# A transformer layer on eight cores: pooling sums, key transposes and late gate products in another order

**Trace summary.** How to read it: one execution, slowest core, us unless ns; L and a number is a source line. 1 busy time by engine, 2 the same in 40 slices (tenths; PEclk the granted TensorE clock), 3 DMA queues, 4 the chain that set the end, 5 groups by cost and what they waited for, 6 DMA issues and landing times.

```text
span 811.5 us, 14345 instructions; the slowest of 8 cores (806.3 to 811.5 us)
## 1 busy us (share of the span) xinstructions
PE 736.8 (91%) x4740; PEld 419.6 (52%) x4740; DVE 472.7 (58%) x716; ACT 362.1 (45%) x620; POOL 224.7 (28%) x248
## 2 busy tenths in 40 slices
PE   0566999988789999999898989999999999999997
PEld 0333555555445555565575455666555555544443
DVE  3155563478736656553535689888888888311112
ACT  3165455875464445422453655655665655100000
POOL 4124402500100010016242533344433344233320
PEclk9968999998899999999999999999999999999999
DMA  9999552498595875239629624722222222213111
GB/s 187 167 258 258 162 102 52 70 101 141 86 165 100 152 117 96 47 73 235 148 35 217 124 55 81 128 53 53 53 53 53 53 40 53 52 52 104 65 65 65
DMA packets 31146, 84.65 MB, mean 104 GB/s; under 512 B 7010, under 2 KB 16610, under 8 KB 25444
## 3 DMA queue, kind: packets, MB, share of 16 engines
q0 software_dynamic: 18432, 70.85, 46.8%
q1 hardware_dynamic: 12644, 12.89, 5.0%
HBM read 128.89 MB, written 10.49 MB: 172 GB/s over the span
## 4 chain that ended last, share of the span: by engine, by line
PE 78%; issue 5%; DMA 5%; DVE 5%; ACT 5%; POOL 2%; DVEq 0%; ACTq 0%; POOLq 0%
PE ps L845 17%; PE ps L864 14%; PE ps L849 9%; PE ps L756 6%; DMA sb_xin_b<-xp 5%; PE ps L782 4%; PE ps L769 3%; PE ps L808 3%; PE ps L645 2%; PE ps L720 2%; PE ps L623 2%; PE ps L634 2%; PE ps L735 2%; PE ps L609 2%; PE ps L699 2%
## 5 line engine op out<-in xcount | busy, mean ns | idle before, releaser
L1058 DVE SCALAR_TENSOR_TENSOR sb_tab<-ps,sb_cvec,sb_tab 128x510 f32<-128x510 f32 (+1 forms) x264 | 196.5, 749 | 30.6 <-ACT sb_tab L1042 12.1
L845 PE MATMUL ps<-sb_hT_p,sb_ring 128*128 128x512 bf16 x704 | 155.9, 379 | 0.3 <-DVE sb_tab L1058 0.3
L1042 ACT ACTIVATE sb_tab<-ps,sb_cvec 128x512 f32<-128x512 f32 x132 | 102.6, 779 | 94.3 <-PE ps L845 61.3
L514 POOL TENSOR_TENSOR sb_actT<-sb_tab 128x512 bf16<-128x512 f32 x66 | 83.9, 1271 | 147.8 <-ACT sb_tab L1023 147.8
L864 PE MATMUL ps<-sb_ring,sb_actT 128*128 128x512 bf16 x528 | 114.1, 379 | 0.0
L845 PEld LDWEIGHTS ps<-sb_hT_p,sb_ring 128*128 128x128 bf16 x704 | 68.6, 98 | 78.9 <-issue 0.8
L864 PEld LDWEIGHTS ps<-sb_ring,sb_actT 128*128 128x128 bf16 x528 | 51.7, 98 | 62.1
L849 PE MATMUL ps<-sb_hT_s,sb_ring 128*128 128x258 bf16 x704 | 81.0, 273 | 1.0 <-DVE sb_tab L1058 1.0
L849 PEld LDWEIGHTS ps<-sb_hT_s,sb_ring 128*128 128x128 bf16 x704 | 68.3, 97 | 14.7 <-issue 1.3
L1050 DVE TENSOR_TENSOR sb_ybuf<-ps,sb_GF 128x512 f32<-128x512 f32 x24 | 16.6, 692 | 93.3 <-PE ps L864 93.3
L966 ACT ACTIVATE sb_PT<-ps 128x514 bf16<-128x514 f32 (+1 forms) x72 | 44.3, 616 | 56.4 <-PE ps L720 55.8
(11 more groups left out here) (190 smaller groups left out, 1034.1 us busy)
## 6 DMA issues: line engine op xcount, KB each, us to landing
sb_ring<-w_mod POOLq DMA_DIRECT2D x12, 1024.0 KB, 12.0
sb_ring<-w_in POOLq DMA_DIRECT2D x11, 1024.0 KB, 16.5
sb_ring<-w_up POOLq DMA_DIRECT2D x11, 1024.0 KB, 10.0
sb_ring<-w_pn POOLq DMA_DIRECT2D x4, 1024.0 KB, 11.5
sb_xres_p<-xp POOLq DMA_DIRECT2D x8, 512.0 KB, 10.9
sb_ring<-w_down POOLq DMA_DIRECT2D x4, 1024.0 KB, 8.1
yp<-sb_ybuf SPq DMA_DIRECT2D x16, 256.0 KB, 2.0
sb_EB<-eb POOLq DMA_DIRECT2D x4, 708.0 KB, 12.3
```

The costliest lines, as they stand in the source:

```text
L514: e.tensor_tensor(out=dst, in0=tab[:, s, 0, :], in1=tab[:, s, 1, :], op=ALU.mult).then_inc(*inc("act.T", k))
L845: i = e.matmul(ps[:, b, :], lhsT=r[:, kc, o0:o0 + 128], rhs=hT_p[:, kc, t * 512:(t + 1) * 512], start=kc == 0, stop=kc == 7)
L1042: e.activation(out=dst, in_=src, func=AF.Identity, scale=cvc[:, ch, 1:2], bias=cvc[:, ch, 3:4]).then_inc(*inc("cv.%s0" % nm, k))
L1058: return e.scalar_tensor_tensor(out=out, in0=a, scalar=s, in1=b, op0=op0, op1=op1)
```

**Timings so far.**

- median of 3 runs: 813.01 us (811.39 to 813.94)
- the profiled execution: 813.03 us, span of its slowest core 811.5 us
- TensorE busy: 736.8 us (91%)
- VectorE busy: 472.7 us (58%)
- ScalarE busy: 362.1 us (45%)
- GpSimd busy: 224.7 us (28%)

**Task.**

```python
def _pool_mixer(p, w_pool, s_pool):
    ...
    for gi, w in enumerate(POOL_WINDOWS):            # windows 2, 4, 8, 16
        ...
        groups.append((seg[:, hi] - seg[:, lo]) / cnt - pf[:, :, sl])
    pooled = jnp.stack(groups, axis=2).astype(p.dtype)
    mixed = jnp.einsum("blgc,gcd->blgd", pooled, w_pool).reshape(B, L, D_POOL)
    return mixed * s_pool

def _merge(pool_out, na_out, gp, gn, w_pool_proj, w_na_proj, w_o):
    a = pool_out @ w_pool_proj
    b = na_out @ w_na_proj
    return (jax.nn.sigmoid(gp) * a + jax.nn.sigmoid(gn) * b) @ w_o

def _layer(x, cond, attend, ...):
    h = _modulated_norm(x, norm_mix_g, sa, ca)
    p, q, k, v, gp, gn = _mixer_inputs(h, w_in, q_norm_g, k_norm_g)   # q, k: RMS norm per head
    na = attend(q, k, v)
    pool = _pool_mixer(p, pool_w, pool_scale)
    x = x + ga * _merge(pool, na, gp, gn, w_pool_proj, w_na_proj, w_o)
    h = _modulated_norm(x, norm_ffn_g, sf, cf)
    x = x + gf * _conv_ffn(h, w_up, ffn_conv_w, ffn_conv_b, w_down)
    return x, k, v
```

**Patch.** In `kv_plan` the steps `K(7)` and `KR(6)` stand behind `K3(1)`, `V(0)`, `KE(1)`. The transposed keys rotate over two PSUM banks (5, 6) in place of one, and the squares over four buffers in place of three. In `q_plan` a `MOD` step stands right behind the third `S` of each round, a pooling step is placed as soon as its projection is in the list (one a step in rounds 0 and 1, two in rounds 2 and 3), and the last projection stands behind the last `PV` but one. In `s_plan` the group maps are split: `X` does the context's half and waits for the context's sums only, `XS` does the latent half and stands in merge groups 1 and 2; one pooling step per attention step in place of two; the last products are no longer mixed with the last divisions. In `late_plan` and `ffn_plan` steps are in another order, and the three bank pairs of the merge rotate from the other end.

```diff
@@ _kv_plan
-    ... + X(8) + K(5) + KR(4) + K(6) + X(9) + KR(5) + K(7) + KR(6)
-    out += K3(1) + V(0) + KE(1) + KR(7) + N(10) + K3(2) + V(1) + KE(2) + ...
+    ... + X(8) + K(5) + KR(4) + K(6) + X(9) + KR(5) + K3(1) + V(0) + KE(1) + K(7) + KR(6)
+    out += KR(7) + N(10) + K3(2) + V(1) + KE(2) + ...
@@ _q_plan
             out.append(("S", (j, b)))
+            if b == 2:
+                out.append(("MOD", 6 + j))
...
-            if j == 3 or b % 2:
+            last = (j, b) == (3, 3)
+            if (j == 3 or b % 2) and not last:
                 out.append(proj.pop(0))
             if j == 3:
                 out.append(("CK", b))
-            elif b == 2:
-                out.append(("MOD", 6 + j))
-            if j == 3 and b == 2:
-                out.append(("MOD", 9))
             if done:
                 out.append(("PV", done))
             done = (j, b)
-            if j == 1 and b == 3 or j >= 2:
-                out += chain[:2]
-                chain = chain[2:]
+            if last:
+                out.append(proj.pop(0))
+            for _ in range(2 if j >= 2 else 1):
+                kind, g = chain[0][1][0:2]
+                if ("PP", (g, 1)) in out if kind == "p" else ("PS", g) in out:
+                    out.append(chain.pop(0))
@@ _sample_plan
-    dense += pieces("B", 0, 0) + pieces("D", 0, 0) + pieces("C", 0, 0) + pieces("B", 0, 1) + [("X", 0)] + pieces("D", 0, 1) + [("X", 1), ("X", 2)] + pieces("C", 0, 1)
-    dense += [("X", 3)] + pieces("A", 0, 0) + pieces("A", 0, 1)
+    dense += pieces("B", 0, 0) + [("X", 0)] + pieces("D", 0, 0) + [("X", 1)] + pieces("C", 0, 0) + pieces("B", 0, 1) + [("X", 2)] + pieces("D", 0, 1) + [("X", 3)] + pieces("C", 0, 1)
+    dense += pieces("A", 0, 0) + pieces("A", 0, 1)
     for oc in range(1, 8):
-        if oc in (2, 3):
-            dense.append(("ROW", oc - 2))
         for t in range(2):
-            dense += [s for m in "BDAC" for s in pieces(m, oc, t)]
+            for m in "BDAC":
+                dense += pieces(m, oc, t)
+                if m == "D" and oc < 3:
+                    dense.append(("XS", 2 * oc + t - 2))
+            if t == 0 and oc in (2, 3):
+                dense.append(("ROW", oc - 2))
...
-        out += chain[:2]
-        chain = chain[2:]
+        out += chain[:1]
+        chain = chain[1:]
...
-    while dense or div:
-        out += dense[:3] + div[:1]
-        dense, div = dense[3:], div[1:]
+    out += dense + div
@@ _late_plan
-    out = S(0, "BDAC") + S(1, "BD") + [("U", "g10")] + S(1, "AC") + [("WO", 0), ("WO", 1)] + ...
-    out += S(2, "BD") + [("NQ", 3)] + R(0, 3) + NX(0) + S(2, "A") + NX(1) + S(2, "C") + NX(2) + S(3, "BD") + NX(3) + [("U", "g11"), ("T2", (0, 0)), ("T2", (0, 1))] + S(3, "AC") + ...
+    out = S(0, "BD") + S(1, "BD") + [("U", "g10")] + S(0, "AC") + S(1, "AC") + [("WO", 0), ("WO", 1)] + ...
+    out += S(2, "BD") + [("NQ", 3)] + S(2, "AC") + R(0, 3) + NX(0) + S(3, "B") + NX(1) + S(3, "D") + [("U", "g11")] + NX(2) + S(3, "A") + NX(3) + S(3, "C") + [("U", "pn1"), ("T2", (0, 0)), ("T2", (0, 1)), ("WO", 4), ...
@@ banks
+    k3=one(5, 6)
-    trip=[(0, 1), (2, 3), (4, 5)]
+    trip=[(4, 5), (2, 3), (0, 1)]
@@ pe_engine
             elif step == "K3":
-                b = take("x5", ("K3", c), (KT_by(c), c))
+                b = take("k3", ("K3", c), (KT_by(c), c))
...
-            elif step == "X":
-                e.wait_ge(*at("pool.out", ("p", k)))
-                e.wait_ge(*at("pool.out", ("s", k)))
+            elif step in ("X", "XS"):
+                e.wait_ge(*at("pool.out", ("p" if step == "X" else "s", k)))
                 e.wait_ge(*at("tables2"))
-                for t in range(4):
+                for t in ((0, 1) if step == "X" else (2, 3)):
@@ act_engine
             elif step == "K":
                 e.wait_ge(*at("K.mm", c))
-                if c >= 3:
-                    e.wait_ge(*at("K.g", c - 3))
+                if c >= 4:
+                    e.wait_ge(*at("K.g", c - 4))
```

More of the change, by code:

```diff
@@ L76, in _kv_plan @@
     out += N(4) + K(0) + N(5) + R(4, 5) + X(4, 5) + K(1) + N(6, 7) + R(6, 7) + X(6, 7) + KR(0) + T(1, 0, 1, 2, 3) + K(2) + TE(1, 0, 1) + KR(1) + TE(1, 2, 3)
-    out += K(3) + KR(2) + KH(1, 0) + K3(0) + KH(1, 1) + N(8) + KR(3) + KE(0) + N(9) + K(4) + R(8, 9) + X(8) + K(5) + KR(4) + K(6) + X(9) + KR(5) + K(7) + KR(6)
-    out += K3(1) + V(0) + KE(1) + KR(7) + N(10) + K3(2) + V(1) + KE(2) + N(11) + R(10, 11) + K3(3) + X(10) + V(2) + KE(3) + K3(4) + V(3) + KE(4) + T(2, 0) + TE(2, 0) + X(11)
+    out += K(3) + KR(2) + KH(1, 0) + K3(0) + KH(1, 1) + N(8) + KR(3) + KE(0) + N(9) + K(4) + R(8, 9) + X(8) + K(5) + KR(4) + K(6) + X(9) + KR(5) + K3(1) + V(0) + KE(1) + K(7) + KR(6)
+    out += KR(7) + N(10) + K3(2) + V(1) + KE(2) + N(11) + R(10, 11) + K3(3) + X(10) + V(2) + KE(3) + K3(4) + V(3) + KE(4) + T(2, 0) + TE(2, 0) + X(11)
     out += N(12) + K3(5) + V(4) + KE(5) + T(2, 1) + TE(2, 1) + N(13) + K3(6) + V(5) + R(12, 13) + KE(6) + T(2, 2) + TE(2, 2) + X(12) + K3(7) + V(6) + KE(7) + T(2, 3) + TE(2, 3) + X(13) + V(7)
@@ L137, in _step_width @@
     return sum(n for _, _, _, n in TILES[t][k][2])
-COST = {"PB": 2, "PD": 2, "PA": 2, "PC": 2, "MB": 2, "MD": 2, "MA": 2, "MC": 2, "X": 3, "ROW": 8}
+COST = {"PB": 2, "PD": 2, "PA": 2, "PC": 2, "MB": 2, "MD": 2, "MA": 2, "MC": 2, "X": 2, "XS": 1, "ROW": 8}
 def _sample_plan(chain):
@@ L193, in _late_plan @@
     R = lambda a, b: [("NR", (a, b))]
[L194 to L197, removed]
+    out = S(0, "BD") + S(1, "BD") + [("U", "g10")] + S(0, "AC") + S(1, "AC") + [("WO", 0), ("WO", 1)] + [("U", "res%d" % t) for t in range(4, 8)] + [("NQ", 0), ("WO", 2), ("NQ", 1), ("WO", 3), ("NQ", 2)]
+    out += S(2, "BD") + [("NQ", 3)] + S(2, "AC") + R(0, 3) + NX(0) + S(3, "B") + NX(1) + S(3, "D") + [("U", "g11")] + NX(2) + S(3, "A") + NX(3) + S(3, "C") + [("U", "pn1"), ("T2", (0, 0)), ("T2", (0, 1)), ("WO", 4), ("T2", (0, 2)), ("WO", 5), ("T2", (0, 3))]
+    out += S(4, "BD") + [("NQ", 4), ("WO", 6), ("NQ", 5)] + S(4, "AC") + [("WO", 7), ("NQ", 6)] + S(5, "BD") + [("U", "up0"), ("NQ", 7)] + [("U", "res%d" % t) for t in range(8, 12)] + S(5, "AC") + R(4, 7) + NX(4)
+    out += S(6, "B") + NX(5) + S(6, "D") + NX(6) + S(6, "A") + NX(7) + S(6, "C") + [("T2", (1, 0))] + S(7, "B") + [("T2", (1, 1))] + S(7, "D") + [("T2", (1, 2))] + S(7, "AC") + [("T2", (1, 3)), ("U", "up1"), ("WO", 12), ("U", "up2"), ("WO", 8), ("NQ", 12)] + R(12, 12) + NX(12)
     for k in range(8, 12):
@@ L203, in _ffn_plan @@
 def _ffn_plan():
-    out = [("F", (0, 0)), ("F", (0, 1)), ("TH", 0), ("F", (1, 0)), ("T2", (2, 0)), ("T2", (2, 1)), ("F", (1, 1)), ("T2", (2, 2)), ("T2", (2, 3)),
+    out = [("F", (0, 0)), ("F", (0, 1)), ("T2", (2, 0)), ("F", (1, 0)), ("T2", (2, 1)), ("T2", (2, 2)), ("F", (1, 1)), ("T2", (2, 3)), ("TH", 0),
            ("F", (2, 0)), ("F", (0, 2)), ("F", (1, 2)), ("ROW", 0), ("ROW", 1), ("F", (2, 1)), ("F", (2, 2))]
@@ L272, in _write_program @@
     kf3, vf3 = sb("kf3", [128, 8, 2, 64], F32, R0_ + 16384), sb("vf3", [128, 8, 2, 64], F32, R0_ + 20480)
+    sqf3 = sb("sqf3", [128, 512], F32, Z + 51744)
     sqf, kb = sb("sqf", [128, 3, 512], F32, W + 61440), sb("kb", [128, 2, 512], BF16, Z + 45568)
@@ L294, in _write_program @@
     one = lambda *bs: [(b,) for b in bs]
-    banks = Turns(mod=one(0, 1, 4, 5), t0=one(4, 5, 6, 7), main1=one(0, 1, 2, 3, 4), x5=one(5), tr=one(6, 7),
+    banks = Turns(mod=one(0, 1, 4, 5), t0=one(4, 5, 6, 7), main1=one(0, 1, 2, 3, 4), x5=one(5), k3=one(5, 6), tr=one(6, 7),
                   Q=one(2, 1, 0), R=one(6), PP=one(3), PS=[(0, 1), (2, 3)], S=[(4, 5)], O1=one(7), O2=[(6, 7)],
-                  main=one(0, 1, 2, 3), pair=[(0, 1), (2, 3)], trip=[(0, 1), (2, 3), (4, 5)],
+                  main=one(0, 1, 2, 3), pair=[(0, 1), (2, 3)], trip=[(4, 5), (2, 3), (0, 1)],
                   uPa=one(0, 2), uPg=one(1, 3), uSa=[(4, 5)], uSg=[(6, 7)], dn=one(0, 1, 2, 3, 4, 5, 6, 7))
@@ L334, in _write_program @@
     KT_by = lambda c: ("K.KT.act", "K.KT.dve")[c % 2]
+    sqk = lambda c: sqf3[:, :] if c % 4 == 3 else sqf[:, c % 4, :]
     kfq = lambda q: kf3[:, :, :, :] if q == 3 else kf[:, q, :, :, :]
@@ L403, in pool_engine @@
                         e.wait_ge(*at(*f))
-                e.tensor_tensor(out=kfc(c), in0=h8(sqf[:, c % 3, :]), in1=gkb.unsqueeze(1).broadcast_to([128, 8, 64]), op=ALU.mult).then_inc(*inc("K.g", c))
+                e.tensor_tensor(out=kfc(c), in0=h8(sqk(c)), in1=gkb.unsqueeze(1).broadcast_to([128, 8, 64]), op=ALU.mult).then_inc(*inc("K.g", c))
                 e.wait_ge(*at("K.g", c))
@@ L902, in act_engine @@
                 e.wait_ge(*at("K.mm", c))
-                if c >= 3:
-                    e.wait_ge(*at("K.g", c - 3))
-                e.activation(out=sqf[:, c % 3, :], in_=ps[:, bank[("K", c)], :], func=AF.Square, scale=0.125).then_inc(*inc("K.sq", c))
+                if c >= 4:
+                    e.wait_ge(*at("K.g", c - 4))
```

(6 more changed lines are left out.)

**Estimate beforehand.** TensorE, busy for 91% of the span, was taken to bound the kernel. Terms of 6, 6, 2 and 3 us sum to 17 us, less some 3 us: 799 us, 8 times in 10 between 790 and 808 us.

**After the run.** Faster: a run takes 1.0% less time than it did.

The changed kernel takes 803.62 us (median of 20 runs) against 812.62 us of the kernel before in the same series. The ratio is 0.9895, with a 95% interval from 0.9883 to 0.9907: 1.1% faster. In some executions the cores of one die show a lower granted clock and a longer time; every ratio here is worked out without these slow runs, while the medians of a series take all of its runs in.

A forecast was written before the change was run, and what follows sets the result against it.

The forecast's parts named there:

- The four terms of the sum: Forecast gains: key stage 6 us, query stage 6 us, context's group maps 2 us, late merge 3 us; together 17 us.
- That TensorE bounds the kernel and only the time before 500 us can be won: Whole kernel: TensorE is busy for 91% of the span and never waits from 500 us on.
- The key stage, 6 us forecast: Transposed keys: second bank and earlier eviction take away most of TensorE's 7.4 us wait and part of the low clock: 6 us.
- The query stage, 6 us forecast: 180 to 220 us: moving about three of eight pooling sums out of round 2 wins under half of 15.7 us: 6 us.
- the early sums: Slower side: sums in rounds 0 and 1 delay the queries' scaling; with exposed late-merge products, 817 us; slower: 0.07.
- the low clock at 6.8 us: Query stage, 180 to 220 us: a granted clock of 0.83 over 40 us is worth 6.8 us, beside 8.9 us idle.
- The group maps, 2 us forecast: Head of the stage after the queries: the context's group maps no longer wait for the latent sums: 2 us.
- The late merge, 3 us forecast: Late merge: TensorE waits twice 1.8 us for VectorE's products; gates of two groups ahead of them win 3 us.
- The discount of 3 us: Whole kernel: some 3 us taken off the 17 us sum for gains that a later wait takes back.

**Why the prediction was right in direction and range, and where its steps failed.**

The prediction was 799 us, a gain of 14 us after 3 us of discount; measured were 803.62 us and 9.0 us. That lies in the range of 790 to 808. The four terms of the sum were 17 us, and the stretches that they name gave 9.9 us: two terms were far too large, and the other two came near by luck, for reasons that were not the forecast ones. The discount of 3 us brought the total nearer.

**What made the kernel faster.** TensorE, busy for 91% of the span, waits less for VectorE and ScalarE to read its products, and runs less often at the lower clock behind such waits, in four stretches that together are 10 us shorter by TensorE's own marks (medians of eight cores). The largest is the latent attention with the group maps, 135.0 to 131.95 us: with the maps put back into bundles of four products, and everything else as changed, it took 135.0 us again and the kernel 806.61 us, 2.0 us more than a kernel with halved maps on the same chip. The query stage gave 2.5 us (71.85 to 69.35), the late merge 2.5 us (105.7 to 103.2), the key stage 1.85 us (63.05 to 61.20). With the late merge and what goes with it in the old order the kernel took 806.03 us, with the query stage's old order 806.38 us.

**That TensorE bounds the kernel and only the time before 500 us can be won** was right. No core of the kernel before shows a wait of TensorE behind 500 us, and the channel sub-layer took 352.2 us before and 352.0 after.

**The key stage, 6 us forecast, 1.85 measured.** This is the first step that failed. It said that a second PSUM bank and an earlier eviction of the transposed keys would take away most of TensorE's wait of 7.4 us. The wait for the keys by VectorE did fall to 1.7 us. But the second bank, number 6, was not free: the normalisation transposes take turns in banks 6 and 7 in the same stretch. The key transposes now waited 2.9 us for the normalised tokens to be read, and the normalisation transposes 1.4 us for the keys. I had read which engine TensorE waited for, not who else owned the new bank. With the two kinds kept in banks of their own the stage took 57.95 us, 5.1 below the kernel before, and the kernel 798.98 us: most of the 6 us was there. (Of that kernel's time some 2.75 us more were won in the query stage, where nothing had been altered, by the clock of most cores.) What the fourth buffer of squares and the two moved key steps give was not tested by itself. The Trainium skill's page "Perfetto Trace Analysis", under Matmul Optimizations, advises to bring all eight PSUM banks into use; this case agrees only in part: with the added bank shared with another kind of product the stage was 1.85 us shorter, and with the kinds kept apart 5.1 us.

**The query stage, 6 us forecast, 2.5 measured.** This is the second step that failed, by a term that the sum left out. Its mechanism was right: VectorE's pooling sums stood ahead of the queries' scaling. Spreading them over the earlier rounds, with the last projection one place later, was worth 6.95 us in this stage: with the modulation products alone put back it took 64.9 us, and with this whole list in its old order 71.85. What was missed is the change's other edit in this list. It puts the modulation products right behind the score products, where their bank is not yet empty: TensorE waited 1.08, 1.08 and 1.44 us for VectorE's copy of a pooling projection, and on most cores the clock fell behind it. From the first context score product to the first cache transpose core 3 took 52.9 us with them there and 47.5 us with them put back; 1.3 us of that were idle time and 4.1 us the lower clock. With the products put back alone the kernel took 799.66 us. The prediction named the early sums as the danger; they did no harm, and the cost came from a move that it did not weigh. The prediction also priced the low clock at 6.8 us, over all 40 us from 180 to 220 us; over the 31.1 us in which TensorE was busy it is 5.3 us. The Trainium skill's page "PSUM — Partial Sum Buffer", under Engine vs sequencer instructions, says that VectorE's queue is strictly first in, first out. The trace agrees: the copy that empties the bank takes 0.68 us and runs right behind a query's scaling of 0.75 us, which had itself waited 0.83 us for ScalarE.

**The group maps, 2 us forecast, 3.05 measured, for another reason.** The prediction had the maps waiting for the latent sums. They did not: with the wait put back alone the stage took 132.4 us, and the kernel 804.6 us. That step of the prediction was wrong, and its term near the measured one by luck. What held TensorE was the eviction of four products in a row by ScalarE, 2.1 us for 0.8 us of products, on a rotation of four banks: in the trace of before a gate product waited 0.82 us for it and the next maps 0.82 and 0.20 us. A branch product placed right behind the last maps waited 1.28 us more for their result, which more banks would not have helped. None of these rows names VectorE's sums. About half of the gain is the clock: TensorE's busy time in the stage fell from 130.3 to 128.8 us on a core near the median, at 0.99 and 1.00. The halving and the later place of the latent half were made together; the single pooling step per attention step was not tested by itself.

**The late merge, 3 us forecast, 2.5 measured.** The size was near, the reason was not. The prediction counted on the gates of two groups ahead of the products. With this merge's old order put back, alone with the old places of the last reciprocals and banks, the stretch took 105.7 us again, but 2.0 of the 2.5 us lie ahead of the merge, between the last attention product and the first gate product (7.0 us before, 5.0 after). There VectorE's last reciprocals now stand behind the last merge products, and the gates start on another pair of banks; the two were not separated. Inside the merge the wait of 1.82 us for VectorE's products is gone, but two of 1.01 us for the output projection are new and the one for the merged tokens grew from 1.06 to 1.66 us: all waits together are 6.0 us before and after, and 0.5 us was won.

**The discount of 3 us** for gains taken back later was too small, and the wrong kind. No later stretch became longer for what was won ahead of it. What was lost was lost inside the stretches, to waits that the change itself made and to the lower clock behind them.

**What to carry to other kernels.**

Before a rotation of buffers gets one more, list every kind of work that uses the new one in that stretch, and in which order. A bank shared with another kind of product turns one wait into two. When a step is moved in a list that several engines walk, look at what must be free when it comes up on the waiting engine, and how far the engine that frees it is behind in its own queue. Several short products of one kind in a row are as slow as their evictions once they fill the rotation; put other work between them, and between them and the product that reads their result.

**What the runs showed of the hardware.**

The same instructions in the same order took different times on the cores of one execution of the changed kernel, by the clock. From the first context score product to the first cache transpose, core 1 took 49.7 us at a clock of 1.00, of which TensorE was busy for 44.9, and core 3 52.9 us at 0.90, busy for 49.2. Core 1, then core 3:

```profile
137.50:187.20 49.70, 44.89 (x410) 24.58 (x409) 34.09 (x65) 39.59 (x76) 13.94 (x23) 1.00 0.74 97
```

```profile
139.30:192.20 52.90, 49.23 (x412) 26.24 (x413) 33.88 (x65) 39.52 (x76) 13.95 (x23) 0.90 0.70 92
```

Core 3 in stretches of 2.5 us, one behind each of its three waits:

```profile
150.00:152.50 2.50, 2.50 (x17) 1.10 (x17) 0.81 (x5) 2.14 (x5) 2.50 (x6) 0.50 0.85 111
...
167.50:170.00 2.50, 2.50 (x19) 1.31 (x13) 1.32 (x5) 2.32 (x5) 0.00 (x0) 0.55 0.86 126
...
185.00:187.50 2.50, 2.50 (x17) 1.45 (x16) 1.16 (x2) 2.32 (x6) 0.53 (x1) 0.64 0.83 157
```

(The columns are busy us of PE, PEld, DVE, ACT and POOL, the clock, the DMA share and GB/s.) TensorE waits for the same copies of VectorE on both, 2.8 us in three waits on core 1 and 3.6 us on core 3, and core 1 waits 2.0 us more for other results of VectorE. On core 3 the clock falls to the lower level, 1.2 GHz, behind each of them, and on core 1 it stays at 2.4 GHz. Three of eight cores of the changed kernel took 49.7 to 50.9 us, the others 52.9 us or more; with two kinds of transposes kept in banks of their own, a change only in the key stage ahead, seven of eight took 49.7 us. Why the clock falls on some cores and not on others was not settled. The Trainium skill's page "TensorE: Matmul & The Clock Gate", under A second HAM failure mode: psum-queue depth-cycling, tells of another kernel in which short idle gaps between groups of products, as it went round the PSUM banks, made the clock go up and down; core 3 agrees (0.90 with three waits of 1.08 to 1.44 us), core 1 does not (1.00 with waits of at most 1.1 us). For a reader of profiles it means that 1 us of waiting at such a place can cost over 2 us (core 3: 3.6 us of waits, and 4.3 us of busy time more than core 1), and that a difference of 3 us between two kernels in one stretch can be the clock of the cores that were looked at: all eight have to be read.
